# Where the top-k mask of a sparse attention is added, and how its bias table is staged

**Profiler page.** The page is one execution under the profiler, slowest core; times in us unless marked ns, Lnnn a source line. Parts: engine busy times, 40 slices in busy tenths (PEclk is TensorE's granted clock), DMA queues, the critical chain, the costliest instruction groups (busy, mean ns, idle before and its releaser), DMA issues.

```text
span 1220.7 us, 13978 instructions
## 1 busy us (share of the span) xinstructions
PE 1162.6 (95%) x5749; PEld 1001.4 (82%) x5749; DVE 552.8 (45%) x1072; ACT 250.3 (21%) x458; POOL 25.5 (2%) x82
## 2 busy tenths in 40 slices
PE   3899889999999999988999999999999999999997
PEld 2688778888888877877888888888788888888885
DVE  6255553555565638552355546565643231111113
ACT  2123313000000045562300000016423320000001
POOL 1000060000000000000000000000000000000000
PEclk8899989999999999998999999999999999999998
DMA  9977645878786652370587778664341335353510
GB/s 347 297 261 262 214 142 181 302 272 296 271 297 241 214 69 70 104 241 1 192 291 283 285 271 287 247 211 137 106 138 35 104 113 198 105 203 107 191 51 35
DMA packets 154161, 234.03 MB, mean 192 GB/s; under 512 B 8761, under 2 KB 126577, under 8 KB 154097
## 3 DMA queue, kind: packets, MB, share of 16 engines
q1 hardware_dynamic: 154097, 233.13, 56.5%
HBM read 231.67 MB, written 1.44 MB: 191 GB/s over the span
## 4 chain that ended last, share of the span: by engine, by line
PE 90%; DVE 6%; ACT 1%; SPq 1%; issue 1%; DMA 1%; ACTq 0%; DVEq 0%
PE PS L586 47%; PE PS L653 18%; PE PS L607 7%; PE PS L597 5%; PE PS L747 2%; PE PS L572 2%; DVE ada_acc L1456 1%; PE PS L975 1%; PE PS L558 1%; DMA ffn_work<-in_final_norm_g 1%; PE PS L1049 1%; DVE work L1725 1%; PE PS L763 1%; DVE top L1724 0%; SPq L388 0%
## 5 line engine op out<-in xcount | busy, mean ns | idle before, releaser
L586 PE MATMUL PS<-hT,slot 128*128 128x256 f32 x2736 | 606.1, 380 | 4.4 <-ACT hT L1158 3.1
L586 PEld LDWEIGHTS PS<-hT,slot 128*128 128x128 f32 x2736 | 520.0, 190 | 77.4 <-issue 6.8
L653 PE MATMUL PS<-act,slot 128*128 128x256 f32 x1056 | 239.1, 380 | 1.4 <-DVE act L1571 1.4
L653 PEld LDWEIGHTS PS<-act,slot 128*128 128x128 f32 x1056 | 200.1, 190 | 30.9 <-DVE act L1571 2.2
L1542 DVE TENSOR_SCALAR ffn_work<-PS,pcol 128x256 f32<-128x256 f32 x100 | 50.7, 541 | 314.3 <-PE PS L586 314.2
L1456 DVE SCALAR_TENSOR_TENSOR ada_acc<-ada_slot,cond,ada_acc 128x1024 f32<-128x1024 f32 x126 | 161.3, 1280 | 6.6 <-DMA ada_slot<-in_ada_w 0.9
L1210 ACT ACTIVATE ffn_work<-ffn_work 128x256 f32<-128x256 f32 x66 | 27.6, 418 | 615.1 <-DVE ffn_work L1552 615.1
L607 PE MATMUL PS<-oT,slot 128*128 128x256 f32 x384 | 89.6, 396 | 10.7 <-DVE oT L1772 7.6
L607 PEld LDWEIGHTS PS<-oT,slot 128*128 128x128 f32 x384 | 76.0, 199 | 23.2 <-DVE oT L1772 8.3
L597 PE MATMUL PS<-xg,slot 128*128 128x257 f32 (+1 forms) x256 | 57.3, 381 | 1.2 <-DVE xT L1506 1.2
L597 PEld LDWEIGHTS PS<-xg,slot 128*128 128x128 f32 (+1 forms) x256 | 47.6, 187 | 9.7 <-issue 2.4
(11 more groups left out here) (250 smaller groups left out, 753.7 us busy)
## 6 DMA issues: line engine op xcount, KB each, us to landing
ada_slot<-in_ada_w SPq DMA_DIRECT2D x144, 512.0 KB, 7.6
slot<-in_ffn_w_up SPq DMA_DIRECT2D x44, 1024.0 KB, 11.5
slot<-in_ffn_w_down SPq DMA_DIRECT2D x22, 1024.0 KB, 4.9
slot<-in_w_up SPq DMA_DIRECT2D x22, 1024.0 KB, 5.1
slot<-in_sb_w_in SPq DMA_DIRECT2D x12, 1024.0 KB, 7.2
slot<-in_w_in SPq DMA_DIRECT2D x11, 1024.0 KB, 5.2
slot<-in_w_down SPq DMA_DIRECT2D x11, 1024.0 KB, 4.9
slot<-in_dsa_w_in SPq DMA_DIRECT2D x10, 1024.0 KB, 5.2
```

What stands on the lines that cost most here:

```text
L586: last = mm(PS[:, bank, half * T:half * T + T], slot[s][:, k, m * P:(m + 1) * P], x[:, k, :], start=k == 0, stop=k == KC - 1)
L653: last = mm(PS[:, c // 2, (c % 2) * T:(c % 2) * T + T], w[:, j_odd * D + c * P:j_odd * D + (c + 1) * P], act[:, j_odd, :], start=start and ...
```

**Starting point.**

- median of 3 runs: 1222.57 us (1222.45 to 1225.42)
- the profiled execution: 1222.45 us, span 1220.7 us
- TensorE (PE) busy: 1162.6 us, 95%
- VectorE (DVE) busy: 552.8 us, 45%
- ScalarE (ACT) busy: 250.3 us, 21%
- GpSimd (POOL) busy: 25.5 us, 2%
- DMA, 16 engines: 56.5% of their span, mean 192 GB/s
- chain that ended last: PE 90%, DVE 6%, ACT 1%, SP queue 1%, issue 1%, DMA 1%
- top-k, its last replacement ends: 478.6 us
- head pairs: 478.6 to about 572 us

**Computes.**

```python
def dsa_attention(h, w_in, q_gain, k_gain, w_uv, w_out, rel_bias):
    ...
    q = rms_norm(q.reshape(B, S, DSA_HEADS, DSA_LATENT), q_gain).astype(jnp.float32)
    k = rms_norm(lat, k_gain).astype(jnp.float32)
    ...
        isc = jnp.where(causal[None], isc, NEG)
        _, sel = lax.top_k(isc, topk)                 # 64 keys of 256 per query
        valid = sel <= t[None, :, None]
        ...
        logits = jnp.einsum('bqhd,bqkd->bqhk', qb, kg) * scale
        bias = rel_bias[t5_bucket(t[None, :, None] - sel)]
        logits = logits + jnp.swapaxes(bias, -1, -2).astype(jnp.float32)
        logits = jnp.where(valid[:, :, None, :], logits, NEG)
        p = jax.nn.softmax(logits, axis=-1)
        return jnp.einsum('bqhk,bqkd->bqhd', p, vg)
...
def first_block(...):      # layer 0 uses stick_breaking_attention, layer 1 dsa_attention
    for i in range(DEPTH):
        mod = cond @ ada_w[i] + ada_b[i]
        ...
        x = x + g1 * mix
        h = rms_norm(x, norm_ffn[i]) * (1.0 + sc2) + sh2
        x = x + g2 * conv_ffn(h, ffn_w_up[i], ffn_conv_w[i], ffn_conv_b[i], ffn_w_down[i])
    return x

def reference(x, ...):
    x = first_block(x, ...)
    return second_block(x, ...)   # window attention and a gated recurrence, then a third FFN
```

**Modification.** The mask of the top-k is now written as bf16 into a tile of its own, `sel_b`, and signals `sel_ready`. TensorE adds it to the scores in PSUM with one product by the bf16 identity per head, 128 x 384, behind the two score products; before pair 0 it waits for `sel_ready`. The function `masked`, the two additions of the mask to the bias of each pair on VectorE, is gone, and the logits of the first 128 queries take their bias from `bias1` too. The distance table goes to HBM 128 times over instead of 16 times, and the bias is read back by one DMA of 128 partitions instead of eight of 16.

```diff
--- before.py
+++ after.py
@@ -40,7 +40,6 @@
 H, DL = 16, 128
 IH, ID = 8, 64
 TOPK = 64
-SKEW = 16
 NBUCKET, NDIST = 32, T + P - 1
 LAT0, QI0, KI0, WI0 = H * DL, H * DL + DL, H * DL + DL + IH * ID, H * DL + DL + IH * ID + ID
 AH = 8
@@ -147,6 +146,7 @@
         rel_rows = sb("rel_rows", [NBUCKET, H])
         rel_cols = sb("rel_cols", [H, NBUCKET])
         rel_dist = sb("rel_dist", [H, NDIST])
+        sel_b = sb("sel_b", [P, 384], BF16)
 
         bias1 = ada_acc[:, 0:H * T].rearrange("p (h n) -> p h n", h=H)
         bias0 = sb("bias0", [P, H, P])
@@ -237,6 +237,7 @@
         k_squared = sem("k_squared")
         kn_ready = sem("kn_ready")
         relu_used = [sem(f"relu_used{m}") for m in range(2)]
+        sel_ready = sem("sel_ready")
         top_step = sem("top_step")
         logits_ready = sem("logits_ready")
         qrs_ready = sem("qrs_ready")
@@ -322,7 +323,7 @@
         FIRST_ROWS = [p for p in params if p[0] < 2]
         LATE_ROWS = [p for p in params if 2 <= p[0] < NROW]
         N_SMALL_DMAS = 9 + len(LATE_ROWS)
-        rel_dram = nc.dram_tensor("rel_dist_scratch", (H, SKEW, NDIST), F32, kind="Internal").ap()
+        rel_dram = nc.dram_tensor("rel_dist_scratch", (H, P, NDIST), F32, kind="Internal").ap()
         oT_flat = oT.rearrange("p c t -> p (c t)")
         att_flat = att_work.rearrange("p h n -> p (h n)")
 
@@ -377,7 +378,7 @@
                     load_ffn_step(l, n + 1, 3 - 3 * (n % 2))
                     if l == 0 and n == 4:
                         sp.wait_ge(rel_ready, 1)
-                        sp.dma_start(rel_dram[:, :, :], rel_dist[:, :].unsqueeze(1).to_broadcast([H, SKEW, NDIST]))\
+                        sp.dma_start(rel_dram[:, :, :], rel_dist[:, :].unsqueeze(1).to_broadcast([H, P, NDIST]))\
                             .then_inc(rel_stored, 16)
                     if l < 2:
                         for v, k in ADA_STEPS[n]:
@@ -440,10 +441,8 @@
             load_q(1)
             sp.wait_ge(rel_stored, 16)
             sp.wait_ge(mods_full, 6)
-            for t in range(0, P, SKEW):
-                sp.dma_start(bias1[t:t + SKEW, :, :], bass.AP(tensor=rel_dram.tensor, offset=rel_dram.offset + P - 1 - t,
-                                                              ap=[[NDIST - 1, SKEW], [SKEW * NDIST, H], [1, T]]))\
-                    .then_inc(bias_loaded, 16)
+            sp.dma_start(bias1[:, :, :], bass.AP(tensor=rel_dram.tensor, offset=rel_dram.offset + P - 1,
+                                                 ap=[[NDIST - 1, P], [P * NDIST, H], [1, T]])).then_inc(bias_loaded, 16)
             for p in range(2, H // 2):
                 load_q(p)
             load_out(1)
@@ -904,8 +903,12 @@
                     for tt in range(2):
                         mm(PS[:, 4 + e, 384 + tt:385 + tt], sq[:, 2 * b + e, tt * P:(tt + 1) * P], ones[:, 0:1],
                            start=tt == 0, stop=True, skip_group_check=True)
-                    mm(PS[:, 4 + e, 0:P], qh[:, b, e, 0:P], kn[:, 0:P], start=False, stop=True, skip_group_check=True)
-                    last = mm(PS[:, 4 + e, P:384], qh[:, b, e, P:T], kn[:, :], start=False, stop=True, skip_group_check=True)
+                    mm(PS[:, 4 + e, 0:P], qh[:, b, e, 0:P], kn[:, 0:P], start=False, stop=False, skip_group_check=True)
+                    mm(PS[:, 4 + e, P:384], qh[:, b, e, P:T], kn[:, :], start=False, stop=False, skip_group_check=True)
+                if p == 0:
+                    pe.wait_ge(sel_ready, 1)
+                for e in range(2):
+                    last = mm(PS[:, 4 + e, 0:384], ident_b[:, :], sel_b[:, :], start=False, stop=True, skip_group_check=True)
                 last.then_inc(unit_full[2], 1)
 
             def turn(p, frees=None):
@@ -1727,15 +1730,7 @@
                     root()
                     dve.scalar_tensor_tensor(kn[:, :], fm[:, 0, :], gqk[:, :], rstd[:, :], ALU.mult, ALU.mult)\
                         .then_inc(kn_ready, 1)
-            link(dve.tensor_scalar(work[:, :], work[:, :], -2e38, NEG, ALU.is_gt, ALU.mult))
-
-            def masked(p):
-
-                two = slice(2 * p, 2 * p + 2)
-                link(dve.tensor_tensor(bias0[:, two, :], bias1[:, two, P:T],
-                                       work[:, 0:P].unsqueeze(1).to_broadcast([P, 2, P]), ALU.add))
-                link(dve.tensor_tensor(bias1[:, two, :], bias1[:, two, :],
-                                       work[:, P:384].unsqueeze(1).to_broadcast([P, 2, T]), ALU.add))
+            dve.tensor_scalar(sel_b[:, :], work[:, :], -2e38, NEG, ALU.is_gt, ALU.mult).then_inc(sel_ready, 1)
 
             def logits(p):
 
@@ -1746,7 +1741,7 @@
                 for e in range(2):
                     n = 2 * b + e
                     dve.scalar_tensor_tensor(esp[:, n, 0:P], PS[:, 4 + e, 0:P], qrs[:, b, e, 0:1],
-                                             bias0[:, 2 * p + e, :], ALU.mult, ALU.add)
+                                             bias1[:, 2 * p + e, P:T], ALU.mult, ALU.add)
                     ins = dve.scalar_tensor_tensor(esp[:, n, P:384], PS[:, 4 + e, P:384], qrs[:, b, e, 1:2],
                                                    bias1[:, 2 * p + e, :], ALU.mult, ALU.add)
                 ins.then_inc(unit_read[2], 1)
@@ -1773,16 +1768,12 @@
                     .then_inc(unit_read[1], 1)
 
             skip(0, 8)
-            dve.wait_ge(bias_loaded, 16 * (P // SKEW))
-            masked(0)
+            dve.wait_ge(bias_loaded, 16)
             logits(0)
-            masked(1)
             probabilities(0)
             for p in range(H // 2):
                 if p < 7:
                     logits(p + 1)
-                if p < 6:
-                    masked(p + 2)
                 read_o(p)
                 if p < 7:
                     probabilities(p + 1)
```

**Forecast.** TensorE was taken to set the pace in the attention's head-pair loop. Attention terms together +1.25 us, plus a first-FFN stall of about 2 us and 0 for the bias load, gave 1225.7 us, range 1222.6 to 1231.0.

**Outcome.**

| | before | after |
|---|---|---|
| median | 1223.99 us (4 runs, 1222.45 to 1226.36) | 1240.30 us (4 runs, 1239.49 to 1241.04) |
| span of the profiled execution | 1220.7 us | 1238.2 us |
| first index sum of the attention starts | 458.0 us | 476.7 us |
| output projection after the last pair starts | 572.96 us | 591.94 us |

The account below looks back on a forecast made before the run.

Parts of the forecast that it names:

- the length of the store: First FFN: growing the table's store from 383 KB to 3.06 MB costs 15 us of all engines, 13 more than before.
- a slack of 11.4 us: First FFN: slabs behind the store had landed at 306.7 us and are needed at about 318.
- a stall of about 2 us: First FFN: TensorE's estimated loss, from 13 us more of store against 11.4 us of slab slack.
- the dent that the small store leaves in a busy queue: DMA rate: the small store cuts three 0.9 us slices by about 0.36 MB, so it costs 1.9 us.
- the mask additions taken from VectorE are off the path: Head-pair loop: VectorE is busy half the time and TensorE never idle, so removing these additions there gains nothing.
- the mask's products on TensorE: Head-pair loop: new products lie on the path at 0.35 us per pair, +1.75 us for pairs 1 to 5.
- The row that the price was taken from: Profile row of a same-shape product: two in a row take 0.43 us, less overlap, taken as 0.35 us per pair.
- TensorE's wait at the loop's end for `oT`: Loop's end: the 4.27 us wait stands behind one pair's mask additions; removal gives -1.2 us, later scores +0.1.
- The first logits: Pair 0: its 1.15 us mask goes but the square root moves behind the new products; start stays 480.4 us, 0.
- The start and the scores of pair 1: Attention's start: waiting for the selection before pair 0's products costs +0.25 us; pair 1's mask products cost 0.35 us.
- the bias load, now one transfer, is off the path: Bias read-back: it moves the same 2 MB and lands 20 us before its use, so 0.

**Why the prediction was wrong.**

**The main cause.** The change writes a distance table from 16 partitions of SBUF to HBM 128 times over instead of 16 times, in one transfer of 3.06 MB, in the middle of the first FFN. It ran at 100 to 106 GB/s and held the queue of all weight loads for about 30 us, and TensorE, which waits for these weights, fell 18.1 us behind in this stage. With the changed table alone (the long store and the one load that reads it back), and the mask still on VectorE, the kernel took 1239.9 us for 1225.4 before, ratio 1.0113 (1.0094 to 1.0132), where the whole change has 1.0132 (1.0110 to 1.0152). With the short store and all the rest of the change it took 1226.9, ratio 0.9999 (0.9984 to 1.0014). With the same bytes stored in eight pieces, and the one load kept, it took 1223.1, again for 1225.4 before. So the one long store is the loss of about 16 us, as far as these runs resolve it.

**The step that failed: the length of the store.** The prediction said that the eightfold store would take 13 us of the queue more than the small one, against a slack of 11.4 us for the two weight slabs behind it, a stall of about 2 us. The mis-sized term is the 13 us: the slabs went out 24.8 us later (318.59 for 293.83 us, 0.6 us of it there before the store). At the measured rate the store takes 3.06 MB / (103 GB/s) = about 30 us, 26 more than the small one at the same rate (3.7 us). The slack was read slightly too large: of the two slabs, for which TensorE waits together, the later one landed at 308.0 us in the kernel before, 10.1 us before its products at 318.13. 26 less 10.1 is 16 us, and these products started 16.1 us late: 9.95 and 4.65 us of waits and 1.5 us by which 16 products between the two waits were slower.

The 13 us had been scaled from the dent that the small store leaves in a busy queue, 1.9 us of all engines for 383 KB, about 200 GB/s, and multiplied by eight. But the small store's bytes moved beside those of its neighbours: the rate behind it falls to 148 and 187 GB/s in some slices of 0.35 us and never to a flat 100, so the dent does not give its own length. The trace of before held two better measures. One is the timeline of SP, one step without the store and the step with it:

```profile
266.80 0.37 SPq L347 DMA_DIRECT2D slot<-in_ffn_w_down  x1
267.21 2.46 SPq L356 DMA_DIRECT2D ada_slot<-in_ada_w  x5
269.82 5.22 SPq L347 DMA_DIRECT2D slot<-in_ffn_w_up  x2
287.52 0.37 SPq L347 DMA_DIRECT2D slot<-in_ffn_w_down  x1
287.93 0.65 SPq L380 DMA_DIRECT2D rel_dist_scratch<-rel_dist  x1
288.63 5.16 SPq L356 DMA_DIRECT2D ada_slot<-in_ada_w  x5
293.83 3.76 SPq L347 DMA_DIRECT2D slot<-in_ffn_w_up  x2
```

The next slabs go out 3.02 us behind the down slab without the store and 6.31 us with it. That is 3.3 us for the small store, and eight times that is 26 us. The other is the bias load, eight transfers into 16 partitions each, which was alone in the queue and ran far below 200 GB/s. DMA view of the kernel before, rate of 436 to 450 us in slices of 0.35 us:

```profile
GB/s 0 0 0 0 59 228 290 158 111 105 123 161 149 117 105 102 123 158 158 102 105 117 114 167 149 105 105 117 111 170 143 105 102 117 120 164 140 108 111 108
```

And of the kernel after, 452 to 470 us in slices of 0.45 us, where one transfer fills 128 partitions with the same 1 KB rows:

```profile
GB/s 36 0 0 0 0 0 0 0 0 14 155 216 259 350 387 389 387 387 389 382 389 385 387 178 7 0 0 0 0 0 0 0 0 0 0 0 0 0 0 0
```

After their first 1.5 us the eight transfers move 102 to 170 GB/s, the one reaches some 387 GB/s. The prediction had noted that load's size and its landing only. The Trainium skill, page "SBUF — State Buffer", section "Door 1: The DMA port swizzle", states that a transfer's bandwidth depends on how many of the 16 SBUF ports its partitions reach, and gives 104 GB/s for partitions 0 to 15, measured. This case's trace agrees, with 100 to 106 GB/s during the long store. With the same rows fed from all 128 partitions the five loads behind the store went out in 9.1 us instead of 29.3, the store landed after 19.8 us instead of 33.0, and the kernel took 1226.3 us, for 1225.4 before.

**What was not looked at: the other loads behind the store.** The prediction judged the slack of the slabs alone. The `ada_w` loads, weights that VectorE sums for a later stage, stand directly behind the store, and the first of them was needed at 306.8 us in the kernel before, the slabs at about 318. VectorE takes them in order, ahead of the product that TensorE needs, and so the first 9.95 us of TensorE's idle time came by way of VectorE. This decided where the time shows and not how much it is: with the store moved behind the `ada_w` loads TensorE waited 15.86 us for the slabs instead, and the kernel took 1239.8 us. The slabs set the total: their products started 16.1 us late in the changed kernel and 15.9 us late in that one.

**Not in the sum: the clock.** The prediction priced a stall as the stall. Behind the wait of 4.65 us 32 products took 8.79 us instead of 7.07, with a granted clock of 0.50 for the first 3 us: 1.7 us that nothing hides, and with the 16.1 us above 17.8 of the 18.1 us. Behind the wait of 9.95 us 16 products took 5.10 us instead of 3.62; these 1.5 us are within the 16.1, as the slabs were later still. A short wait was enough: with the store fed from 128 partitions TensorE waited 1.95 us, and the 32 products behind it took 8.83 us.

**The attention: its parts right, its sum too high.** The prediction held that TensorE sets the pace of the head-pair loop, that the mask additions taken from VectorE are off the path but for two places, and that the mask's products on TensorE cost 0.35 us per pair; 1.25 us in all. From its first index sum to the output projection the attention took 115.24 us for 114.96, +0.3 us. Per pair the products cost 0.32 us (11.09 for 10.77). The row that the price was taken from, a mean of 423 ns, was partly read at a low clock; in the changed kernel one such product shows 327 ns. TensorE's wait at the loop's end for `oT`, the mixed values, fell by 1.43 us, where 1.2 was said. The first logits gained 0.24 us, where 0 was said: the square root did move behind the new product, and ate most of the removed 1.15 us. Two terms make the sum too high. The start and the scores of pair 1 were put at 0.60 us and cost 0.2 (11.81 for 11.60 us from the mask to the projections behind pair 1's scores). And the products behind the two waits for `oT` took 6.91 and 7.73 us instead of 7.13 and 8.00, 0.5 us that the sum did not have. That half microsecond may be chance: with the short store and the same attention the first of them took 7.13 us again, and the attention 115.7 us. That the bias load, now one transfer, is off the path was right: in the kernel before its last bytes moved 25 us ahead of its use (the prediction said 20), in the changed kernel 36 us.

**What to carry to other kernels.**

Before a transfer grows, find its rate where it runs alone, or the rate of another that touches as few partitions, or see how much later the small one makes the loads behind it go out; the dent it leaves among other transfers says too little. In a queue of weight loads a long slow transfer costs its length less the smallest slack towards the engine that sets the pace, here 26 us less 10, and the products behind the wait can be slower too. It costs next to nothing when it is cut into pieces that fit each step's idle DMA time (1223.1 us here), and little when it is fed from all 128 partitions (1226.3 us). Work taken from an engine that is off the path is worth only what it shortens at the ends of the loop, here 1.4 us at the wait for `oT`, less than the some 2 us of the products that replaced it.

**What the runs showed of the hardware.**

A DMA transfer from 16 partitions to HBM ran at 100 to 106 GB/s with the 16 DMA engines counted 8 or 9 tenths busy, so busy DMA engines are no sign of a high rate. While it ran, the issuing engine could send only one 512 KB load every 5 us: the queue holds back the issue as well, and the slabs of the next step were issued 25 us late (318.59 for 293.83). Behind waits of TensorE of 1.95, 4.65 and 15.86 us, in three kernels, the same 32 products took 8.83, 8.79 and 8.78 us instead of 7.07: the short wait cost as much in clock as the long one. Two products by the bf16 identity, 128x384, among float32 products cost TensorE 0.32 us per pair of heads, although the profile shows each of them with 0.33 us: they overlap.
